# Two 1 MB weight chunks in one transfer of 2 MB, from the first gate chunk to the last three

### Which function is being tuned?

```python
D_MODEL = 2048
D_FF = 5632
def _merge_and_ffn(x, o_na, o_mla, mod, w_o, ln1_g, ln1_b, w_gu, w_down, ln2_g, ln2_b):
    sh1, sc1, g1, sh2, sc2, g2 = mod
    ...
    x = _layernorm(ALPHA * x + g1 * o, ln1_g, ln1_b)
    h = x * (1 + sc2) + sh2
    gate, up = jnp.split(h @ w_gu, 2, axis=-1)
    f = (jax.nn.silu(gate) * up) @ w_down
    return _layernorm(ALPHA * x + g2 * f, ln2_g, ln2_b)
```

### Which lines change?

Beginning with the first gate chunk, two consecutive weight chunks, where neither is a mod chunk nor one of the last three, are loaded by one transfer of 256 rows of 8 KB into two slots. The transfer is issued when both slots are free, and it signals one semaphore, that of the first chunk's slot, when both chunks have landed. `slot_table` picks for a pair the two slots that come free first. There are 64 pairs: chunks 149 and 150, 152 to 163, 166 to 179, and 181 to 280.

```diff
+def paired():
+
+    first, n = set(), AT["w", "gu", 0, 0]
+    while n + 1 < LAST:
+        if STREAM[n][0] == STREAM[n + 1][0] == "w":
+            first.add(n)
+            n += 1
+        n += 1
+    return first
+
+
+PAIRS = paired()
...
         fit = [i for i in range(SLOTS) if last_step[i] < step]
-        x = min(fit, key=lambda i: free_at[i])
+        if len(slot) in PAIRS:
+            two = sorted(sorted(fit, key=lambda i: free_at[i])[0:2])
+            land = max([land] + [free_at[i] for i in two]) + CHUNK
+        if len(slot) in PAIRS or len(slot) - 1 in PAIRS:
+            x = two.pop(0)
+        else:
+            x = min(fit, key=lambda i: free_at[i])
         land = max(land, free_at[x]) + CHUNK
...
+def landings():
+
+    signal, counts, issued = [], [], [0] * SLOTS
+    for n, x in enumerate(SLOT):
+        second = n - 1 in PAIRS
+        if not second:
+            issued[x] += 1
+        signal.append(SLOT[n - 1] if second else x)
+        counts.append(16 * issued[signal[n]])
+    return signal, counts
+
+
+LANDS_ON, LANDED = landings()
...
             for n, s in enumerate(STREAM):
-                if BEFORE[n] is not None:
+                if BEFORE[n] is not None and n - 1 not in PAIRS:
                     sp.wait_ge(*released[BEFORE[n]])
                 wide = 1024 if s[1] == "kr" else 2048
-                if n >= LAST:
+                if n in PAIRS:
+                    sp.wait_ge(*released[BEFORE[n + 1]])
+                    step = SLOT[n + 1] - SLOT[n]
+                    sp.dma_start(raw[:, SLOT[n]:SLOT[n + 1] + 1:step, :],
+                                 wstream[n:n + 2, :, 0:2048].rearrange("n p c -> p n c")).then_inc(loaded[SLOT[n]], 16)
+                elif n - 1 in PAIRS:
+                    pass
+                elif n >= LAST:
                     sp.dma_start(raw[:, SLOT[n], 0:1024], wstream[n][:, 0:1024]).then_inc(loaded[SLOT[n]], 16)
...
-                act.wait_ge(loaded[SLOT[n]], 16 * NTH[n])
+                act.wait_ge(loaded[LANDS_ON[n]], LANDED[n])
```

More of the change, by code:

```diff
@@ L889, in row_sum @@
                 n, w = AT[s], raw[:, SLOT[AT[s]], :]
-                dve.wait_ge(loaded[SLOT[n]], 16 * NTH[n])
+                dve.wait_ge(loaded[LANDS_ON[n]], LANDED[n])
                 W.scalar_tensor_tensor(out=w, in0=w, scalar=1.0, in1=condb[:, :], op0=ALU.mult, op1=ALU.mult,
@@ L1304, in raw_product @@
                 n = AT[s]
-                pe.wait_ge(loaded[SLOT[n]], 16 * NTH[n])
+                pe.wait_ge(loaded[LANDS_ON[n]], LANDED[n])
                 w = raw[:, SLOT[n], :].rearrange("p (l c) -> p l c", l=KL)
```

### What does the profiler show before the change?

The page is one execution under the profiler, slowest core; times in us unless marked ns, Lnnn a source line. Parts: engine busy times, 40 slices in busy tenths (PEclk is TensorE's granted clock), DMA queues, the critical chain, the costliest instruction groups (busy, mean ns, idle before and its releaser), DMA issues.

```text
span 929.2 us, 9791 instructions; the slowest of 8 cores (923.7 to 929.2 us)
## 1 busy us (share of the span) xinstructions
PE 818.3 (88%) x3726; PEld 652.6 (70%) x3726; DVE 750.8 (81%) x823; ACT 506.7 (55%) x633; POOL 15.6 (2%) x33
## 2 busy tenths in 40 slices
PE   3199799989988989883996999999999999999996
PEld 1187679877957879653774877677777777766786
DVE  2676777879787899998798887889987888787887
ACT  1243355354333333442777766677676777666665
POOL 1000000000021000000000000000000000000000
PEclk9999878888786878886897999999999999999998
DMA  8999999999999999999999999999999999999991
GB/s 271 347 342 333 335 345 340 336 338 342 333 328 331 320 340 342 345 336 338 342 340 344 336 341 338 342 339 342 331 348 339 346 335 340 340 342 339 337 335 64
DMA packets 44352, 306.71 MB, mean 330 GB/s; under 512 B 5585, under 2 KB 5729, under 8 KB 7953
## 3 DMA queue, kind: packets, MB, share of 16 engines
q1 hardware_dynamic: 41906, 298.35, 94.2%
q0 software_dynamic: 1760, 7.58, 2.7%
q10 hardware_dynamic: 640, 0.15, 0.1%
HBM read 304.68 MB, written 1.38 MB: 329 GB/s over the span
## 4 chain that ended last, share of the span: by engine, by line
DMA 47%; PE 28%; DVE 14%; ACT 7%; issue 3%; ACTq 0%; SPq 0%; DVEq 0%
DMA raw<-in_wstream 47%; DVE low L883 6%; DVE raw L891 5%; ACT whi L667 4%; PE banks L1271 4%; PE banks L1266 3%; PE banks L1267 3%; PE banks L1186 2%; PE banks L1187 2%; PE banks L1192 2%; PE banks L1210 2%; PE banks L1217 1%; PE banks L1211 1%; PE banks L1317 1%; PE banks L1142 1%
## 5 line engine op out<-in xcount | busy, mean ns | idle before, releaser
L883 DVE TENSOR_TENSOR low<-raw,whi 128x1024 fp32r<-128x1024 f32 x368 | 432.7, 1221 | 118.5 <-ACT whi L667 117.4
L667 ACT ACTIVATE whi<-raw 128x1024 fp32r<-128x1024 f32 x368 | 370.2, 1052 | 243.8 <-DMA raw<-in_wstream 235.4
L891 DVE SCALAR_TENSOR_TENSOR raw<-raw,condb 128x2048 f32<-128x2048 f32 x96 | 218.2, 2285 | 32.1 <-DMA raw<-in_wstream 20.8
L1266 PE MATMUL banks<-whi,h2h 128*128 128x512 f32 x352 | 143.9, 409 | 7.7 <-ACT whi L667 7.6
L1267 PE MATMUL banks<-whi,h2l 128*128 128x512 f32 x352 | 140.0, 398 | 0.0
L1271 PE MATMUL banks<-low,h2h 128*128 128x512 f32 x352 | 115.8, 411 | 2.9 <-DVE low L883 1.9
L1186 PE MATMUL banks<-whi,hx 128*128 128x512 f32 x176 | 77.6, 441 | 13.6 <-ACT whi L667 13.1
L1266 PEld LDWEIGHTS banks<-whi,h2h 128*128 128x128 f32 x352 | 67.7, 192 | 28.5 <-ACT whi L667 13.1
L1271 PEld LDWEIGHTS banks<-low,h2h 128*128 128x128 f32 x352 | 63.5, 191 | 31.3 <-DVE low L883 20.2
L1267 PEld LDWEIGHTS banks<-whi,h2l 128*128 128x128 f32 x352 | 67.8, 193 | 13.6
L1187 PE MATMUL banks<-whi,hx 128*128 128x512 f32 x176 | 75.8, 431 | 0.0
(11 more groups left out here) (215 smaller groups left out, 1042.2 us busy)
## 6 DMA issues: line engine op xcount, KB each, us to landing
raw<-in_wstream SPq DMA_DIRECT2D x280, 1024.0 KB, 16.7
xg<-in_xkeys POOLq DMA_DIRECT2D x4, 1024.0 KB, 11.9
raw<-in_wstream SPq DMA_DIRECT2D x7, 512.0 KB, 13.9
rpbr<-in_rpb POOLq DMA_DIRECT2D x8, 136.0 KB, 8.7
out_y<-yT SPq DMA_DIRECT2D x4, 256.0 KB, 2.4
V<-in_vc POOLq DMA_DIRECT2D x1, 512.0 KB, 16.2
KTt<-in_kcT POOLq DMA_DIRECT2D x1, 512.0 KB, 10.6
ropek<-in_rope_keys POOLq DMA_DIRECT2D x1, 256.0 KB, 10.0
```

The lines of the kernel that those rows point to most:

```text
L667: A(whi[:, m % HALVES, :], raw[:, SLOT[n], x * 1024:(x + 1) * 1024], ACT.Copy).then_inc(hi_ready, 1)
L883: W.tensor_tensor(low_half(n, x), raw[:, SLOT[n], x * 1024:(x + 1) * 1024], whi[:, m % HALVES, :].bitcast(f32), ALU.subtract).then_inc(lo_ ...
L891: W.scalar_tensor_tensor(out=w, in0=w, scalar=1.0, in1=condb[:, :], op0=ALU.mult, op1=ALU.mult, accum_out=msum[:, 8 * g + i:8 * g + i + 1] ...
L1266: mm(out, xh[:, kb + kk, :], hi[:, w], start=first and kk == 0, stop=False)
```

### How long did it take before?

| | |
|---|---|
| time, median of 3 runs | 931.6 us (931.24 to 953.31) |
| the profiled execution: its time, and its span on the slowest core | 930.99 us, 929.2 us |
| span of the eight cores | 923.7 to 929.2 us |
| busy: TensorE, VectorE, ScalarE | 818.3, 750.8, 506.7 us |
| read from HBM by one core | 304.68 MB, 329 GB/s over the span |
| share of the weight transfers in the chain that ended last | 47% |

### Faster or slower?

The edit cost 0.63% of the run time.

The changed kernel takes 936.67 us (median of 4 runs, 936.25 to 937.62), the kernel before 931.42 us (median of 4). The ratio is 1.0063, with a 95% interval of 1.0051 to 1.0074: the change costs about 5 us (5.2 between the medians) and lies within 2%. The profiled execution took 936.92 us with a span of 935.1 us on the slowest core, against 930.99 and 929.2 us before.

The account below looks back on a forecast made before the run. The prediction took the weight stream to bound the feed-forward part, with TensorE close behind. Body about 0, end 2.5 us, boundaries 1.5 us gained: 931.6 + 2.5 - 1.5 = 932.6 us, between 925 and 942 us in 8 cases of 10.

Parts of the forecast that it names:

- the class: Whole kernel: time within 2% of before, chance 0.87; faster by over 2% 0.04, slower by over 2% 0.09.
- three terms of the sum: Whole kernel: body about 0, end 2.5 us later, fewer transfer boundaries 1.5 us gained, added to 931.6 us.
- the end of the kernel: Before the final three chunks: second last chunk ready only with the last, work 2.5 us later, TensorE without room.
- The body of the stream: Feed-forward weight stream: the 16 DMA engines stay full, so the time changes by about 0.
- a gain of 1.5 us: Weight stream: 64 fewer transfers save perhaps 1 to 2 us at boundaries, which no profile row prices.
- The stream bounds this part: Feed-forward part: DMA engines busy throughout 600 to 800 us at 340 GB/s, 3.08 us a chunk against ScalarE's 2.01.
- The queue gets shallower: Weight stream: about 5.4 chunks queued before; with pairs 12.3 us less 4.9 us leaves 7.4 us of transfers, an estimate.
- The way to slower: Weight stream: queue runs dry by 0.3 us a pair, adding 19 us, 953 us; slower by over 2% had 0.09.
- the strongest way to faster: Weight stream: 0.1 us per boundary, 64 fewer give 6.4 us; with the end's 2.5 us, 927.7 us; no separate chance.

### Why was the prediction right in sign and too small?

The forecast was 932.6 us, 1.0 us slower, within 925 to 942 us and within 2%. The kernel took 936.67 us, 5.2 us slower than before. The direction and the class held. Of the three terms of the sum one held: the end of the kernel, 2.5 us, was measured at 2.0. The body of the stream was to change by 0 and lost 3.1 us on the mean core and 8.0 us on the slowest, and a gain of 1.5 us did not come. That the small sum had the right sign is partly luck, since two of its terms were wrong.

The main cause of the 5.2 us is that the two chunks of a pair come by one transfer with one signal, so that both become usable only when both have landed. With the same pairs, slots and issue times but a transfer and a signal for each chunk, the kernel took 931.42 us against 931.02 us: nothing clear of noise was left of the loss. The cost has two places. At the end the last pair is ready late, and the cores need 0.5 to 3.8 us more behind the landing of the last weights, 2.0 us in the mean (15.76 to 17.73). That part comes of using two chunks together, and is shown apart: with single transfers and only the use of both chunks together, the kernel took 933.53 us, 2.5 us more, with 18.0 us behind the last landing and the landing itself 0.8 us later. The other place is the stream, whose last weights land 3.1 us later in the mean of the cores. That it goes with the joined transfer is shown (with landings apart they came at 910.7 us, as before); whether it takes the joint issue and the joint use together, or the 2 MB transfer itself, is not, as no run issued two single transfers together and waited for both.

- **The stream bounds this part, and the bytes stay the same.** Right. The stream moves 340 GB/s before, and most of the time after is lost where it moves less: core 0 fell to 311 and 319 GB/s in the two stretches around the first norm (470 to 540 us, where TensorE multiplies with no weight for about 10 us and frees no slot), and its lost stream time adds up to 8.1 of the 9.5 us by which its span grew.
- **The queue gets shallower, but an estimated 7.4 us of transfers remain in it, so the body changes by about 0.** This is the step that failed. It took the 16.7 us to landing over 3.08 us as 5.4 chunks in the queue. By the packets of core 0 only 3.4 chunks had not been moved; the rest was moved and not yet signalled. The 16 steps of a chunk's semaphore came 7.1 us apart from the first to the last there (median, 580 to 680 us). The Trainium skill says why a landing can trail its bytes, in "DMA: Bandwidth & Descriptors", section "Why a DMA increments its semaphore by 16 and not by 1": the engines finish independently, and only the full count means that all data are there. The trace agrees, by these 7.1 us and by the gap between 5.4 and 3.4 chunks. With pairs the low points around the norm were 0.7 chunks on core 0, 2.2 us of transfers instead of 7.4, and the stream fell to 311 GB/s; in the long stretch they were 1.1 to 1.9 chunks, 3.4 to 5.9 us.
- **The way to slower: a queue that runs dry by 0.3 us a pair, 953 us.** It was the right way with the wrong size, since the stream fell in places and on some cores, not at each pair. A core with a low clock lost more than others: cores at a mean clock up to 0.885 took 934.0 us in the changed kernel, the others 928.7, where the kernel before has 927.2 against 927.0. It is not that a full queue had covered them before: core 6 had only 1.6 chunks that were not moved while its clock was 0.81, fewer than core 4 of the changed kernel (2.1), and yet it moved 336 GB/s against 333 and ended at 926.1 us. With pairs around the norm alone core 4 had 1.9 chunks and the same mean clock in the long stretch as core 4 of the changed kernel (0.91), and it moved 336 GB/s as well. Nor is a low mean clock needed: of the four runs of the changed kernel, whose slowest cores stood at 934.5 to 935.8 us, one had no core below 0.897.
- **The end is 2.5 us later, as the second last chunk before the final three is ready only with the last.** Right, and well sized. From the landing of the last weights to the end it took 2.0 us more in the mean of the eight cores (15.76 to 17.73), 2.2 us more in the two other kernels whose last chunks are usable only in twos, and no more where they are signalled singly (15.6 and 14.9). Even core 2, whose span shrank from 927.5 to 926.8 us, spent 1.9 us more there (16.0 to 17.9) and was only saved by weights that landed 2.5 us earlier. With a third of TensorE's products left out the same pairs cost only 0.5 us at the end (15.2 to 15.7), so it was right, too, that TensorE had no room to make it up.
- **Fewer boundaries between transfers give 1 to 2 us.** No gain: where the stream keeps its rate, 2 MB transfers move what 1 MB transfers do (core 2, 580 to 880 us: 339 GB/s before and after). There are about 48 boundaries fewer in that stretch, and at 0.1 us each, the price that the strongest way to faster put on one, they would have given 1.6%, over 5 GB/s. The Trainium skill, in "DMA: Bandwidth & Descriptors", section "Anatomy of one DMA — SWDGE (gpsimd) path", holds the bubble of a semaphore write to be about one cycle on trn2. It says so of transfers that GpSimd issues; these come from SyncE, and their equal rates do not speak against it.

What stays open is how the loss of the stream comes about. With a short queue and single chunks the kernel took 1.9 us more (933.1 against 931.22 us, at a third less TensorE work in this part, with intervals that overlap), and by the trace the stream fell with it around the norm and not in the long stretch. Pairs cost 5.5 us at the same TensorE work on another chip (945.6 against 940.13 us), about half of it in the long stretch. Pairs that began behind the norm cost 8.3 us (939.27 us), pairs up to there only 0.6 us (931.57 us). In the late pairs a 5.1 us stand of TensorE came ahead of a spell at a granted clock of 0.8, and more cores had a low mean clock in the kernels with common landing or use (8 of 32, 12 of 64 and 18 of 32, against 14 of 184 before). But the early pairs had them too (18 of 80), at little cost (928.2 against 926.7 us), so that the pairs bring the spells about is argued, not shown.

### What carries over to other kernels?

A transfer that covers two buffers makes the first chunk wait for the second, so its slot comes back later, in a ring of seven that were all in use. The plainest price is at the end of the stream, about 2 us here in the mean of the cores, and it is saved if the last transfers signal singly. Where transfers are already queued, joining them buys no bandwidth, and if they must be issued together they should still signal apart. Count the reserve of a stream as bytes issued and not yet moved at its low point, not as time to landing times rate, and look at it where the consumer stops, here the norm. It tells where a stream can fall, and not by itself how much time that costs: pairs around the norm alone had low points of 1.0 to 1.4 chunks there, and the kernel took 0.6 us more, within the interval of the measurement.

### What did the runs show of the hardware?

- A transfer's landing trails its bytes by 1.5 to 2.9 chunks of 1.05 MB, by core: on core 0 of the kernel before 5.4 chunks were issued and not signalled, and 3.4 not moved (580 to 680 us). The 16 steps of one chunk's semaphore spread over 7.1 us there, and over 4.0 to 9.9 us on the cores 2, 4 and 6.
- The granted clock of all eight cores is mostly 1.00 in the long stretch with all of them multiplying, yet the cores of a pair (4 and 5 in the changed kernel, 6 and 7 before) drop together to 0.81 for about 160 us (cores 0 and 1 of the changed kernel for about 100 us). The Trainium skill, in "TensorE: Matmul & The Clock Gate", Part 1, names a clock of 13/16, 1.95 GHz, that a whole die takes together. The rows at 0.81 agree with that level, and not with the whole die: in the changed kernel cores 6 and 7 stayed at 0.98 while cores 4 and 5, of the same die, were at 0.81 (580 to 680 us).
- The same kernel took 931.02, 952.8 and 933.99 us on three chips. On the slow one all mean clocks were up to 0.885, and leaving out a third of TensorE's products in this part gave 1.3% (ratio 0.9868); on the last one it gave 0.25% (0.9975). Whether TensorE or the stream is the limit depended on the chip.
